# Behind the last expert: where its shares, their squares and the next loads are placed

## The edit

- The last unit's second four shares go into banks 1, 7, 2 and 3, so that its eight shares use six banks; they wait for two additions, not four, and for the other readers of banks 1 and 7.
- VectorE's additions of the last unit move behind the test for extra blocks, into both arms of the branch.
- In the arm without extra blocks ScalarE squares a tile of `hidden` as soon as its own addition is done. With extra blocks the squares follow the loop.
- TensorE turns two of the eight context tiles, then sums the squares, then turns the other six, then spreads the root. Before, it turned all eight ahead of the sums.
- The queue of loads waits for the extra blocks only if there are any; the 2 MB load of the tokens for these blocks moves into the branch too.

```diff
@@ -526,13 +526,21 @@
 
         def pe_strip_norm(pe, mm, sq, root):
 
+            pe_strip_sums(pe, mm, sq, range(DT))
+            pe_spread_root(pe, mm, root)
+
+        def pe_strip_sums(pe, mm, sq, tiles):
+
             pe.wait_ge(to_act.free, to_act.room())
             bank = to_act.fill()
-            for k in range(DT):
+            for k in tiles:
                 pe.wait_ge(sq_ready.sem, sq_ready.next(pe))
                 for q4 in range(TT):
-                    ins = mm(bank[32 * q4:32 * q4 + 32, 0:P], ones[:, 0:32], sq[:, k, q4 * P:(q4 + 1) * P], k == 0, k == DT - 1)
+                    ins = mm(bank[32 * q4:32 * q4 + 32, 0:P], ones[:, 0:32], sq[:, k, q4 * P:(q4 + 1) * P], k == tiles[0], k == tiles[-1])
             ins.then_inc(to_act.full, 1)
+
+        def pe_spread_root(pe, mm, root):
+
             pe.wait_ge(root_ready.sem, root_ready.next(pe))
             pe.wait_ge(to_dve.free, to_dve.room())
             bank = to_dve.fill()
@@ -2686,6 +2694,14 @@
             if u != HOLDS:
                 mm.done(panels.used[pair[1][0]])
 
+        LAST_BANKS = (2, 3, 4, 5, 1, 7, 2, 3)
+
+        def pe_wait_last_added(pe, bank):
+
+            if bank in LAST_BANKS:
+                i = max(i for i in range(DT) if LAST_BANKS[i] == bank)
...
+
         def share_tile(u, i):
 
             if UNITS[u][2] == QUARTER:
@@ -2693,6 +2709,12 @@
             if UNITS[u][2] == 96:
                 return i // 4 + (0, 4, 2, 6)[i % 4]
             return i if UNITS[u][2] == S else 4 * (i % 2) + i // 2
+
+        def share_bank(u, i):
+
+            if u == N_UNITS - 1:
+                return psum[LAST_BANKS[i]]
+            return moe_y(y_fill(u, chunks(u) + i))
 
         def pe_share(pe, mm, u, i):
 
@@ -2709,13 +2731,19 @@
             if UNITS[u][2] == QUARTER:
                 if i % 4:
                     return
-                strips = [(slice(j * QUARTER, (j + 1) * QUARTER), y_fill(u, chunks(u) + i + j)) for j in range(4)]
+                strips = [(slice(j * QUARTER, (j + 1) * QUARTER), share_bank(u, i + j)) for j in range(4)]
                 f = slice(i // 4 * P, (i // 4 + 1) * P)
-                pe.wait_ge(shares_free, strips[3][1])
-                for h, no in strips:
-                    mm(moe_y(no)[:, :], y_hi[h, f], tokens_r[h, 0, :], True, False)
-                for h, no in strips:
-                    mm(moe_y(no)[:, :], y_lo[h, f], tokens_r[h, 0, :], False, True).then_inc(shares_full, 1)
+                if u == N_UNITS - 1 and i:
+                    pe.wait_ge(moe_in.free, moe_in.all_sent())
+                    pe.wait_ge(moe_t.free, moe_t.all_sent())
+                    pe.wait_ge(moe_i.free, moe_i.all_sent())
+                    pe.wait_ge(shares_free, Y_BANKS + y_fill(u, chunks(u) + 1))
+                else:
+                    pe.wait_ge(shares_free, y_fill(u, chunks(u) + i + 3))
+                for h, bank in strips:
+                    mm(bank[:, :], y_hi[h, f], tokens_r[h, 0, :], True, False)
+                for h, bank in strips:
+                    mm(bank[:, :], y_lo[h, f], tokens_r[h, 0, :], False, True).then_inc(shares_full, 1)
                 return
             halves = [slice(j * HALF, (j + 1) * HALF) for j in range(2)]
             if UNITS[u][2] == 96:
@@ -2843,19 +2871,23 @@
                     dve.wait_ge(hidden_ready.sem, hidden_ready.next(dve))
                 if u < N_UNITS and chunks(u) == 2:
                     dve_expert_act(dve, step, u, 0)
-                if u:
+                if u and u < N_UNITS:
                     dve_add_shares(dve, u - 1, 0)
                 if u < N_UNITS:
                     dve_expert_act(dve, step, u, chunks(u) - 1)
-                if u:
+                if u and u < N_UNITS:
                     dve_add_shares(dve, u - 1, 4)
-            dve.wait_ge(shares_free, y_fill(N_UNITS, 0) - 1 + Y_BANKS)
 
         def dve_add_shares(dve, u, first):
             for i in range(first, first + 4):
-                m, no = share_tile(u, i), y_fill(u, chunks(u) + i)
-                dve.wait_ge(shares_full, no)
-                dve.tensor_tensor(hidden[:, m, :], hidden[:, m, :], moe_y(no)[:, :], ALU.add).then_inc(shares_free, 1)
+                m = share_tile(u, i)
+                dve.wait_ge(shares_full, y_fill(u, chunks(u) + i))
+                dve.tensor_tensor(hidden[:, m, :], hidden[:, m, :], share_bank(u, i)[:, :], ALU.add).then_inc(shares_free, 1)
+
+        def dve_last_shares(dve):
+            for i in (0, 4):
+                dve_add_shares(dve, N_UNITS - 1, i)
+            dve.wait_ge(shares_free, y_fill(N_UNITS, 0) - 1 + Y_BANKS)
 
         def dve_expert_act(dve, step, u, c):
             cc = chunk_cols(u, c)
@@ -2938,14 +2970,18 @@
             v = bgu[:, bass.ds(e, 1), first:first + 4].rearrange("p e f -> p (e f)")
             return v.rearrange("p (f s) -> p f s", s=1).broadcast_to([P, 4, S])
 
-        def extra_blocks(eng, taken, skipped=None):
+        def extra_blocks(eng, taken, skipped=None, begun=None, ended=None):
 
             first_block = eng.value_load(extra_b[0:1, 0:1], min_val=0, max_val=XBLOCKS)
             with eng.If(first_block > 0):
+                if begun is not None:
+                    begun()
                 with eng.Fori(0, EXTRAS) as j:
                     b = eng.value_load(extra_b[0:1, bass.ds(j, 1)], min_val=0, max_val=XBLOCKS)
                     e = eng.value_load(extra_e[0:1, bass.ds(j, 1)], min_val=0, max_val=NE - 1)
                     taken(j, e, b)
+                if ended is not None:
+                    ended()
             if skipped is not None:
                 with eng.Else():
                     skipped()
@@ -2960,14 +2996,16 @@
                 src = w[:, (i % 4) * 512:(i % 4 + 1) * 512].rearrange("(k p) c -> p k c", p=P)
                 return sp.dma_start(x_panels[i % 4][:, :].rearrange("p (k c) -> p k c", k=DT), src)
 
-            sp.wait_ge(panels.used[X_TOKENS], panels.loads[X_TOKENS].value())
-            sp.dma_start(x_tokens, token_rows.rearrange("(t p) d -> p t d", p=P)).then_inc(extra_tok, 16)
             ctx_ring.load(sp, a["ctx_2"][0])
             sp.dma_start(dt_w, a["w_in_2"][0][:, 3328:3360].rearrange("(k p) c -> p k c", p=P))\
                 .then_inc(ctx_ring.loaded[0], 16)
             sp.wait_ge(extras_ready.sem, extras_ready.next(sp))
-            sp.wait_ge(moe_done.sem, moe_done.next(sp, 3))
-            sp.wait_ge(extra_tok, 16)
+
+            def begun():
+                sp.wait_ge(panels.used[X_TOKENS], panels.loads[X_TOKENS].value())
+                sp.dma_start(x_tokens, token_rows.rearrange("(t p) d -> p t d", p=P)).then_inc(extra_tok, 16)
+                sp.wait_ge(moe_done.sem, moe_done.next(sp, 3))
+                sp.wait_ge(extra_tok, 16)
...
-            def skipped():
-                sp.wait_ge(turn, 1)
-
-            extra_blocks(sp, taken, skipped)
+            def ended():
+                sp.wait_ge(turn, EXTRAS * STAGES + 1)
+
+            extra_blocks(sp, taken, begun=begun, ended=ended)
 
         def dve_extra(dve, step):
-            dve.sem_inc(moe_done.sem, 1)
-            dve.wait_ge(moe_done.sem, moe_done.next(dve, 3))
             dve.wait_ge(extras_ready.sem, extras_ready.next(dve))
-            dve.sem_inc(turn, 1)
+
+            def begun():
+                dve_last_shares(dve)
+                dve.sem_inc(moe_done.sem, 1)
+                dve.wait_ge(moe_done.sem, moe_done.next(dve, 3))
+                dve.sem_inc(turn, 1)
...
             def skipped():
-                dve.sem_inc(turn, EXTRAS * STAGES)
-
-            extra_blocks(dve, taken, skipped)
-            dve.wait_ge(turn, EXTRAS * STAGES + 1)
+                dve_last_shares(dve)
+
+            extra_blocks(dve, taken, skipped, begun)
 
         def pe_extra(pe, mm):
             pe.sem_inc(moe_done.sem, 1)
@@ -3075,8 +3115,10 @@
                     if m == DT - 1:
                         ins.then_inc(turn, 1)
 
-            extra_blocks(pe, taken)
-            pe.wait_ge(shares_free, y_fill(N_UNITS, 0) - 1 + Y_BANKS)
+            def ended():
+                pe.wait_ge(turn, EXTRAS * STAGES + 1)
+
+            extra_blocks(pe, taken, ended=ended)
...
-            extra_blocks(act, taken)
+            def skipped():
+                act.preload_act_table_set(LN_EXP)
+                for i in range(DT):
+                    m = share_tile(N_UNITS - 1, i)
+                    act.wait_ge(shares_free, Y_BANKS + y_fill(N_UNITS - 1, 1 + i))
+                    act.activation(m_sq[:, m, :], hidden[:, m, :], ACT.Square).then_inc(sq_ready.sem, 1)
+
+            def ended():
+                act.preload_act_table_set(LN_EXP)
+                act.wait_ge(turn, EXTRAS * STAGES + 1)
+                for i in range(DT):
+                    m = share_tile(N_UNITS - 1, i)
+                    act.activation(m_sq[:, m, :], hidden[:, m, :], ACT.Square).then_inc(sq_ready.sem, 1)
+
+            extra_blocks(act, taken, skipped, ended=ended)
```

(26 more changed lines are left out.)

## The computation

```python
def moe_ffn(h, router_w, router_b, w_gu, b_gu, w_down, b_down):
    ...
    yb = lax.map(expert_block, (xb, block_e)).reshape(cap, D_)
    out = jnp.zeros((N + 1, D_), f32).at[tok_buf].add(yb.astype(f32) * w_buf[:, None])[:N]
    return out.reshape(B_, T_, D_).astype(h.dtype)

# end of first_block
        ff = moe_ffn(hn2, router_w[l], router_b[l], exp_w_gu[l], exp_b_gu[l], exp_w_down[l], exp_b_down[l])
        h = h + g2[:, None, :] * rmsnorm(ff, ffn_post_g[l])
    return h

# start of hybrid_layer
    h = modulate(rms_norm(x, norm1), shift1, scale1)
    hc = modulate(rms_norm(xc, norm1), cc_mod[:D_MODEL], cc_mod[D_MODEL:2 * D_MODEL])
    u = h @ w_in
```

## Where the time went without the edit

| | |
|---|---|
| time, median of 3 runs | 2781.66 us (2781.04 to 2784.18) |
| the profiled execution, its own time | 2782.11 us |
| its span in the profile | 2780.5 us |
| TensorE (PE) busy | 2676.9 us, 96% |
| VectorE (DVE) busy | 1230.1 us, 44% |
| ScalarE (ACT) busy | 557.4 us, 20% |
| share of PE in the chain that ended last | 88% |
| share of DVE in it | 7% |

### Profiler output for the unedited kernel

One profiled execution on the slowest core, in us unless ns is written; L12 is line 12 of the kernel. 1 busy time (PEld: TensorE's weight loads), 2 busy tenths in 40 slices (PEclk: granted clock), 3 DMA queues, 4 the chain that ended last, 5 costly groups with the idle time before them and its releaser, 6 DMA issues.

```text
span 2780.5 us, 37040 instructions
## 1 busy us (share of the span) xinstructions
PE 2676.9 (96%) x15185; PEld 1559.6 (56%) x15186; DVE 1230.1 (44%) x2157; ACT 557.4 (20%) x1068; POOL 187.8 (7%) x282
## 2 busy tenths in 40 slices
PE   7999999899999999999979999999999999999998
PEld 3556644445444444444445545555545577888887
DVE  5963543233433333333353366535134436565652
ACT  3313311011001111000042143324134401211101
POOL 3320200000000000000000023200000000000000
PEclk9999989999999999999999999999999999999999
DMA  7246677999999999999984200110110114122220
GB/s 248 72 152 220 225 289 282 403 407 400 400 400 399 399 399 392 397 397 396 401 307 149 91 1 31 54 61 31 46 61 16 46 61 151 61 91 76 99 83 31
DMA packets 194152, 571.76 MB, mean 206 GB/s; under 512 B 15037, under 2 KB 23716, under 8 KB 193956
## 3 DMA queue, kind: packets, MB, share of 16 engines
q1 hardware_dynamic: 188576, 554.66, 52.8%
q0 software_dynamic: 4640, 14.48, 1.7%
q10 hardware_dynamic: 772, 0.26, 0.0%
HBM read 563.09 MB, written 4.19 MB: 204 GB/s over the span
## 4 chain that ended last, share of the span: by engine, by line
PE 88%; DVE 7%; DMA 2%; ACT 1%; issue 1%; SPq 0%; DVEq 0%; ACTq 0%
PE psum_all L240 65%; PE psum_all L250 19%; PE psum_all L258 4%; DVE scratch L1345 1%; DMA panels<-in_exp_w_gu 1%; DMA panels<-in_ada_w 1%; DVE hidden L2858 1%; DVE scratch L1402 1%; SPq L217 0%; DVE panels L1345 0%; ACT scratch L2557 0%; DVE scratch L1414 0%; DVE resid L1990 0%; DVE panels L1402 0%; DVE scratch L4222 0%
## 5 line engine op out<-in xcount | busy, mean ns | idle before, releaser
L240 PE MATMUL psum_all<-panels,scratch 128*32 128x256 f32 (+4 forms) x6104 | 888.4, 472 | 9.5 <-issue 5.8
L240 PEld LDWEIGHTS psum_all<-panels,scratch 128*32 128x32 f32 (+2 forms) x6104 | 357.7, 129 | 480.9 <-issue 410.1
L240 PE MATMUL psum_all<-hidden,panels 128*128 128x512 f32 (+1 forms) x960 | 424.8, 600 | 2.7 <-ACT hidden L510 2.4
L240 PEld LDWEIGHTS psum_all<-hidden,panels 128*128 128x128 f32 (+1 forms) x960 | 173.4, 189 | 210.4 <-issue 200.4
L250 PE MATMUL psum_all<-panels 128*128 128x256 f32 x896 | 200.2, 380 | 0.1
L2858 DVE TENSOR_TENSOR hidden<-hidden,psum_all 128x512 f32<-128x512 f32 x264 | 163.4, 681 | 82.4 <-PE psum_all L240 82.4
L250 PEld LDWEIGHTS psum_all<-panels 128*128 128x128 f32 x896 | 170.5, 190 | 24.1 <-issue 1.0
L250 PE MATMUL psum_all<-hidden,panels 128*128 128x256 f32 x784 | 178.7, 383 | 1.9 <-ACT hidden L510 1.7
L240 PE MATMUL psum_all<-scratch 128*64 128x128 f32 (+9 forms) x1284 | 157.2, 345 | 15.0 <-ACTq L4307 4.3
L250 PEld LDWEIGHTS psum_all<-hidden,panels 128*128 128x128 f32 x784 | 150.4, 192 | 23.4 <-issue 3.0
L2840 DVE SCALAR_TENSOR_TENSOR y_low<-psum_all,scratch,y_high 128x512 fp32r<-128x512 f32 (+1 forms) x48 | 31.5, 656 | 268.9 <-ACT y_high L2811 268.9
(11 more groups left out here) (449 smaller groups left out, 2685.4 us busy)
## 6 DMA issues: line engine op xcount, KB each, us to landing
panels<-in_exp_w_gu SPq DMA_DIRECT2D x128, 2048.0 KB, 19.6
panels<-in_exp_w_down SPq DMA_DIRECT2D x64, 2048.0 KB, 18.4
panels<-in_w_in SPq DMA_DIRECT2D x17, 2048.0 KB, 8.9
panels<-in_w_mod SPq DMA_DIRECT2D x11, 2048.0 KB, 7.9
panels<-in_ada_w SPq DMA_DIRECT2D x14, 1024.0 KB, 7.7
panels<-in_ada_w SPq DMA_DIRECT2D x5, 2048.0 KB, 21.1
panels<-in_ffn_w_gate SPq DMA_DIRECT2D x5, 2048.0 KB, 8.7
panels<-in_ffn_w_up SPq DMA_DIRECT2D x5, 2048.0 KB, 7.8
```

Source lines behind the costliest of these rows:

```text
L240: ins = self.pe.matmul(out, lhsT, rhs, start=start, stop=stop)
```

## A guess before measuring

TensorE bounds the kernel, except for the chain of waits behind the last expert. Sums 6.4 us earlier, partly given back by six turns, left 4.5 us at the spread root; 4.7 us in all gave 2777.0 us, range 2775.0 to 2779.6.

## Timing with the edit

The kernel needs nearly the same time, 0.24% more.

The changed kernel takes 2791.71 us in the median of 20 runs (2784.71 to 2795.37); the kernel before, run beside it, 2783.21 us (2780.49 to 2787.1). The ratio is 1.0024, with a 95% interval of 1.0018 to 1.0031: 6.7 us slower by the ratio, which is taken over all the runs; the two medians are 8.5 us apart. It was forecast faster.

A forecast was written before the change was run, and what follows sets the result against it.

The forecast's parts named there:

- The pause between the additions: VectorE's additions of the last expert: their 1.31 us pause goes, so the last ends near 1424.9.
- The squares: Behind the last additions: at 0.53 us each against 0.62 per addition, the last square ends near 1425.5.
- VectorE was to lose up to 0.8 us in the branch: Ahead of the additions: VectorE passes the branch in 0.88 us of idle time, perhaps overrunning by up to 0.8 us.
- The sums: TensorE's sums of the squares: end near 1426.4, 6.4 us earlier than before.
- The term for TensorE: At the sums: TensorE comes late from two turns, so the sums end near 1426.4.
- The six turns: Between sums and spreading: 2.7 us at granted clock 0.50, instead of a 0.87 us wait for the root.
- The loads: Second block's weight loads: start earlier, were not waited for before; the removed 2 MB load is off the path.
- The sentence on the way to a slower kernel: Second block: early loads, code order or half clock lose 8 us against 4.7 gained, giving 2785 us; slower 0.04.
- The 4.7 us: Whole kernel: total gain counted from the change, giving 2777.0 us.

## Afterwards

### Why the prediction was wrong

The prediction said 2777.0 us, 4.7 us faster: the pause between the two fours of additions goes, the squares follow the additions, the sums on TensorE end 6.4 us earlier, 1.9 of that is given back by the six turns ahead of the spreading, and the earlier loads harm nothing. Measured were 2791.71 us against 2783.21, ratio 1.0024.

The main cause of the loss is the freed loads. TensorE jumps over the code of the extra blocks and then stands until its next 16 KB of instructions have come by DMA: in all eight traces its first matmul behind the jump starts 1.5 to 1.6 us after such a packet has ended, early or late. With only the loads moved, and nothing else of the change, the kernel took 2789.86 us, ratio 1.0021 (1.0011 to 1.0031), which is most of the 1.0024. And with the turns of the context put first again, loads held until the last addition, which meet the second fetch, gave 1.0024 (1.0013 to 1.0035), while two loads early and the others from the root, which meet no fetch but for the tail of the second load, gave 0.9995 (0.9986 to 1.0004). In the trace of the changed kernel TensorE stands 6.21 us behind its last share instead of 3.47, and again 3.79 us inside the sums, waiting for no data and no semaphore; the first instruction packet starts 3.5 us after the last share, amid loads at 385 GB/s, and 1.0 us after it with idle DMA engines in the kernel before; the second starts 3.3 us after the first turn, and 0.6 us before. The distance from the first matmul of the last shares to the first addition of the normed sum grew from 15.74 to 22.28 us, 6.5 of the 6.6 us between the two profiled executions. There is a second cause, the new order of TensorE's work, told below; and holding all loads back until the root, with that order kept, shortened the distance to 17.00 us but left the ratio at 1.0023. The Trainium skill, page "Runtime: NRT & Kernel Launch", section "Instruction fetch mechanics", says that a taken branch out of the two pages held "forces a DMA fetch of the target page before execution can continue", and that pages are 16 KiB. The packets of the trace agree, 123 for 2.02 MB, and so do the stops, each of which ends behind a packet. The same section of the Trainium skill has the crossing of a 16 KiB boundary as mostly hidden. Here the second fetch was hidden in the kernel before, which has no stop there, and not in the changed kernel, which stood 3.79 us; the measurement decides.

Point by point:

- The pause between the additions was to go, 1.31 us. It fell to 0.18, and the additions end at 1425.25 (forecast 1424.9). Right.
- The squares were to end near 1425.5. They end at 1425.91, 6.4 us earlier than before. Right.
- VectorE was to lose up to 0.8 us in the branch. Its first addition came at 1420.11 instead of 1419.94: 0.17 us.
- The sums were to end near 1426.4, as TensorE comes late only by two turns. This is the step that failed: TensorE's start behind the branch. They ended at 1438.05. The term for TensorE had the two turns and not its own way across the branch, although the chain of before had 0.95 us of issue between the last addition and the first turn; the profile puts the 3.47 us ahead of that turn down to VectorE's additions, but these had ended 0.95 us before it. With the DMA engines idle or nearly so, six traces, that of before among them, put 3.35 to 4.07 us between its last share and its first turn. In the kernel before most of this ran while VectorE added, and so cost only 0.95. Making the additions and squares earlier only lays it bare: the last share ended 0.93 us earlier, and that is all that TensorE's start could gain.
- The six turns were to give back 1.9 us. From the end of the sums to the first addition of the normed sum it took 3.45 us after and 2.16 before: 1.3. What ended last there was not TensorE's turns or the spread root, ready by 1440.82, but VectorE's copies of the six turned tiles and its factors, which ran from 1438.46 to the addition at 1441.50; the prediction had these end at about the same time. And the move cost twice more. Ahead of the sums the sixteen long matmuls had covered the second fetch and had run while the granted clock was 0.50; with only four of them and a stop ahead the sums came at 0.50 themselves (51 matmuls in 3.20 us, 64 in 2.03 before). The stop does the same by itself: with sixteen ahead and a stop of 2.62 us behind them, the 64 took 3.64. With all turns put first again, under loads timed not to meet the fetches, the distance fell from 17.53 to 15.49 us and the ratio from 1.0011 to 0.9995 (0.9986 to 1.0004).
- The loads were to start earlier and harm nothing. They began at 1408.57 instead of 1428.03, no consumer had waited for them, and they took the idle DMA time that the fetches had used. The sentence on the way to a slower kernel had early loads that make an engine wait for instructions, but placed it in the second block, with 2785 us and a chance of 0.04. It came at the seam itself.
- The 4.7 us did not come in any arrangement. Even the best arrangement tried, six banks, squares inside the branch, turns first and no load in the way of a fetch, is not faster than the kernel before beyond its interval (0.9986 to 1.0004). The seam hangs on TensorE's fetch behind the branch and not on the additions.

Open: the changed kernel with its loads held until the root took 2789.48 us, ratio 1.0023 (1.0014 to 1.0031), while its one trace lost 1.3 us in the seam and stood 1.49 us for weights; seven of its eleven executions took 2787.16 to 2792.99 us, and none of these was traced. The changed kernel's median, too, is 3.0 us above its one traced execution. Also not seen is why a fetch packet waits behind bulk packets; only that it starts later is shown.

### What to carry to other kernels

Where an engine jumps over code, look at the instruction queue's packets beside the bulk loads: a load that nobody waits for is not free if it runs while a fetch is asked for, at the branch and once more at the next 16 KB. A stop put down to "issue" in the profile, on the chain and inside a run of equal matmuls, is the sign of it. Before shortening what leads up to a branch, subtract from the gain the time in which each engine behind it crosses it, and keep long matmuls, not short ones, as its first work there, with no load under way while they run.

### What the runs showed of the hardware

- TensorE's way over one skipped block of code took 3.35 to 4.07 us from its last matmul to its next with DMA nearly idle, and 6.21 and 6.71 us with bulk loads under way at 385 and 387 GB/s. The instruction packet itself took 1.0 to 1.4 us of it, and the next matmul came 1.5 to 1.6 us after the packet's end. VectorE's, over its own skipped block, cost 0.17 us of the same stretch.
- The fetch after that one has little slack: a load issued at 1428.03 us, 0.9 us after the first turn, did no harm in the kernel before; loads issued from 1425.54, a microsecond ahead of it, cost a stop of 2.62 us.
- Taking work away ahead of a short run of matmuls can slow the run: the granted clock was 0.50 from 1423 to 1435 in the windows of the changed kernel, in which TensorE was busy for 2.2 of 12 us, and 1.00 again in the kernel before from 1431 on, after 3.65 us of turns.
